# A transformer layer with a seven-product down projection: stored rows return earlier, sums and sample copies stand at other places

### Which function is being tuned?

```python
def gathered_attention(q, k, v, idx, valid):          # DSA: 8 query heads, 2 kv heads
    ks, vs = gather(k, idx), gather(v, idx)
    qg = q.reshape(B, Q, KVH, H // KVH, Dh)
    s = jnp.einsum('bqhgd,bqnhd->bqhgn', qg, ks) * Dh ** -0.5
    p = jax.nn.softmax(jnp.where(valid[:, :, None, None, :], s, -jnp.inf), axis=-1)
    return jnp.einsum('bqhgn,bqnhd->bqhgd', p, vs)

def post_sublayers(x, mix, ln1_g, ln1_b, w_gate, w_up, w_down, ln2_g, ln2_b):
    h = layer_norm(ALPHA * x + mix, ln1_g, ln1_b)
    f = (jax.nn.silu(h @ w_gate) * (h @ w_up)) @ w_down     # 1024 -> 2816 -> 1024
    return layer_norm(ALPHA * h + f, ln2_g, ln2_b)
```

### What was edited?

Six things change. The rows stored away return in two loads at the end of gate and up instead of one behind the stores of the down projection's first steps, and the last block's activation sums get a place of their own. The weight sums of the down projection are spread over the pieces 3 to 20 (two in four of them), and the activation sums stand after the weight sums of gate and up. The columns of the samples are copied by ScalarE instead of GpSimd. The gain and shift of the last normalisation are loaded at steps 27 and 28, and the sample rows are scaled two steps later. In the sparse attention both heads' halves of the sample queries share one diagonal tile per group, so each logits chunk is one matmul instead of two. Two of the places at which the output weights are split shift.

```diff
--- before.py
+++ after.py
@@ -1694,8 +1694,8 @@
 M_FIRST = 0
 Q_ORDER = [7, 3, 6, 2, 5, NT, 1, 4, 0]
 Q_GROUPS = [(1, 2), (3, 4, 5), (6, 7), (8,)]
-W_ACT = {-1: (0, 1, 2), 3: (3, 4, 5, 6), 6: (7,)}
-W_DVE = {(-1, 0): (0,), (0, 0): (1,), (0, 1): (2,), (3, 0): (3, 4), (3, 1): (5, 6), (6, 1): (7,)}
+W_ACT = {-1: (0, 1, 2), 3: (3, 4), 4: (5, 6), 6: (7,)}
+W_DVE = {(-1, 0): (0,), (0, 0): (1,), (0, 1): (2,), (3, 1): (3, 4), (4, 1): (5, 6), (6, 1): (7,)}
 
 
 def load_dsa_rows(nc, sp, d, c):
@@ -1723,7 +1723,7 @@
         exp_b = tp("dsa_exp_b", [P, 4 * SEQ], F32)
         scales = areas("dsa_scales", [P, 4 * P], F32)
         kT_new = areas("dsa_kT_new", [P, 2, NEW], F32)
-        q_diag = areas("dsa_q_diag", [P, 4, P], F32)
+        q_diag = areas("dsa_q_diag", [P, KV_H, P], F32)
         q_row, k_row = c["q_row"], c["k_row"]
         late = Places(nc, c["after_mix"] + 29696, c["after_k_row"] - 4 * D)
         v_past = late("dsa_v_past", [P, NT, P], F32)
@@ -1883,7 +1883,7 @@
                     continue
                 for a in range(2):
                     col = (2 * a + r) * NEW
-                    last = nc.vector.tensor_scalar(q_diag[part, a::2, col:col + NEW], q[part, a::2, :], SCALE, None, ALU.mult)
+                    last = nc.vector.tensor_scalar(q_diag[part, :, col:col + NEW], q[part, a::2, :], SCALE, None, ALU.mult)
             last.then_inc(q_lo, 1)
 
         def dve_first(dve):
@@ -1925,9 +1925,8 @@
                 pe.wait_ge(late_loaded, 160)
             for k0 in list(range(0, PAST, 512)) + [PAST]:
                 k1 = min(k0 + 512, KEYS_S)
-                for a in range(2):
-                    r = kT_past[:, g, k0:k1] if k0 < PAST else kT_new[:, g, :]
-                    mm = nc.tensor.matmul(out[:, k0:k1], q_diag[:, 2 * g + a, :], r, start=a == 0, stop=a == 1)
+                r = kT_past[:, g, k0:k1] if k0 < PAST else kT_new[:, g, :]
+                mm = nc.tensor.matmul(out[:, k0:k1], q_diag[:, g, :], r, start=True, stop=True)
             return mm
 
         def sample_values(pe, it, k0, kn):
@@ -2261,7 +2260,7 @@
 LATE = 6
 SAMPLES_FROM = 4
 S_OUT = 2 * NB + 3
-S_SCALE = S_OUT + 3
+S_SCALE = S_OUT + 5
 
 
 TILE_ORDER = [1, 2, 3, 0]
@@ -2278,6 +2277,11 @@
 TILE_BY_TILE = [4, 0, 0, 3, 0, 0, LATE]
 ADDED = [[(0, 1), (4, 0), (4, 1)], [(0, 0)], [(0, 1)], [(4, 1)], [(0, 1)], [(4, 0), (4, 1)], [(4, 0)]]
 STEPS = 7 * NB
+T_TWICE = (5, 9, 13, 17)
+T_OF = {}
+for _m in range(3, 2 * NB - 1):
+    _n = sum(len(x) for x in T_OF.values())
+    T_OF[_m] = range(_n, _n + 1 + (_m in T_TWICE))
 
 
 def wide(s):
@@ -2379,6 +2383,7 @@
         for s in range(2):
             w_hi.append(high(f"w_hi{s}", [P, KH, P], F32R))
             w_lo.append(high(f"w_lo{s}", [P, KH, P], F32R))
+        mixed_at = high.at
         mixed = {n: high(f"w_{n}", [P, KH, P], F32) for n in ("S1", "S2", "S3", "S4")}
         gated_at = high.at
         gated = high("gated", [P, 2, 2, PART], F32)
@@ -2404,7 +2409,8 @@
             [raw_at, b11 + 4 * size, raw_at + 4 * KD * 2 * P, t2 + 10 * size])]
         kept_at = c["rows_at"] + 4 * 4 * D
         t_parts = [Places(nc, x, x + 4 * D)(f"down_t{i}", [P, 4, 2 * P], F32) for i, x in enumerate((kept_at, kept_at + 4 * D))]
-        s_parts = Places(nc, kept_at + 8 * D, kept_at + 16 * D)("down_s", [P, 4, 4 * P], F32)
+        s_parts = [Places(nc, kept_at + 8 * D, kept_at + 16 * D)("down_s", [P, 4, 4 * P], F32),
+                   Places(nc, mixed_at, mixed_at + 8 * D)("down_s_last", [P, 4, 4 * P], F32)]
         at = Places(nc, gated_at, spare_at)
         gain, shift = at("ln2_gain", [P, D], F32), at("ln2_shift", [P, D], F32)
         a_pair = Places(nc, sums_at, c["after_mix"])("act_sample_pair", [P, NF, 2 * NEW], F32R)
@@ -2495,20 +2501,24 @@
 
             def store_s(b):
                 sp.wait_ge(s_summed, 4 * (b + 1))
-                sp.dma_start(d["down_a"][A_AT["S1"]:A_AT["S4"] + 1, b].rearrange("i p n -> p i n"), s_parts[:, :, :])\
+                sp.dma_start(d["down_a"][A_AT["S1"]:A_AT["S4"] + 1, b].rearrange("i p n -> p i n"),
+                             s_parts[b == NB - 1][:, :, :])\
                     .then_inc(s_stored, 16)
 
             def load_t(n):
                 if n < 2:
                     sp.wait_ge(rows_moved, 16)
                 else:
-                    sp.wait_ge(t_stored, t_stored_at + 16 * (n - 1))
+                    sp.wait_ge(t_stored, t_stored_at + 16 * t_issued[0])
                 b, at = n // 2, n % 2 * 2 * P
                 for f in range(2):
                     rows = d["w_down"][(2 * b + f) * P:(2 * b + f + 1) * P, :].rearrange("p (h n) -> p h n", h=2)
                     sp.dma_start(t_parts[n % 2][:, 2 * f:2 * f + 2, :], rows[:, :, at:at + 2 * P]).then_inc(t_loaded, 16)
 
+            t_issued = [0]
+
             def store_t(n):
+                t_issued[0] += 1
                 sp.wait_ge(t_summed, 4 * (n + 1))
                 b, at = n // 2, n % 2 * 2 * P
                 sp.dma_start(d["down_w"][:, b, :, at:at + 2 * P].rearrange("i p n -> p i n"), t_parts[n % 2][:, :, :])\
@@ -2547,39 +2557,35 @@
             sp.wait_ge(h_tr, transposed("T4", 3))
             load(1)
             sp.dma_start(d["kept"].rearrange("t p n -> p t n"), y[:, 4:NT, :]).then_inc(rows_moved, 16)
-            for b in range(NB):
-                if b >= 1:
-                    store_a(b - 1)
-                    store_s(b - 1)
-                load_t(2 * b)
-                if b >= 1:
-                    store_t(2 * b - 1)
-                if b < NB - 1:
-                    load(2 * b + 2)
-                else:
-                    load_step(0)
-                load_t(2 * b + 1)
-                store_t(2 * b)
-                if b < NB - 1:
-                    load(2 * b + 3)
+            for m in range(NM):
+                if m % 2 == 0 and m:
+                    store_a(m // 2 - 1)
+                    store_s(m // 2 - 1)
+                for n in T_OF.get(m, ()):
+                    store_t(n)
+                for n in T_OF.get(m + 1, ()):
+                    load_t(n)
+                if m + 2 < NM:
+                    load(m + 2)
+            sp.wait_ge(s_stored, s_stored_at + 16 * (NB - 1))
+            sp.dma_start(y[:, 6:NT, :], d["kept"][2:4].rearrange("t p n -> p t n")).then_inc(rows_moved, 16)
+            sp.wait_ge(t_stored, t_stored_at + 16 * NM)
+            load_step(0)
+            sp.dma_start(y[:, 4:6, :], d["kept"][0:2].rearrange("t p n -> p t n")).then_inc(rows_moved, 16)
             for s in range(1, 6):
                 load_step(s)
             store_a(NB - 1)
             load_step(6)
             store_s(NB - 1)
             load_step(7)
-            store_t(NM - 1)
-            sp.wait_ge(t_stored, t_stored_at + 16 * NM)
-            sp.wait_ge(s_stored, s_stored_at + 16 * NB)
-            sp.dma_start(y[:, 4:NT, :], d["kept"].rearrange("t p n -> p t n")).then_inc(rows_moved, 16)
-            sp.wait_ge(a_stored, 48 * NB)
-            sp.dma_start(gain[:, :], d["ln2_g"].partition_broadcast(P)).then_inc(ln_loaded, 16)
-            sp.dma_start(shift[:, :], d["ln2_b"].partition_broadcast(P)).then_inc(ln_loaded, 16)
-            stored = {S_SCALE + 2: (NT, 0)}
             for s in range(8, STEPS):
                 load_step(s)
-                if s in stored:
-                    store_rows(*stored[s])
+                if s == S_OUT + 2:
+                    sp.dma_start(gain[:, :], d["ln2_g"].partition_broadcast(P)).then_inc(ln_loaded, 16)
+                elif s == S_OUT + 3:
+                    sp.dma_start(shift[:, :], d["ln2_b"].partition_broadcast(P)).then_inc(ln_loaded, 16)
+                elif s == S_SCALE + 5:
+                    store_rows(NT, 0)
             for i in range(4):
                 store_rows(i, 1 + i)
             for i, t in enumerate(LN_ROUND[1][:2]):
@@ -2828,6 +2834,13 @@
                     act.wait_ge(u3_done, m)
                 nc.scalar.copy(two(p1[:, :]), area("X")).then_inc(p1_copied, 1)
 
+            def keep_samples(b):
+                act.wait_ge(times_up, 3 * b + 3)
+                act.wait_ge(c11_done, b + 1)
+                nc.scalar.copy(
+                    a_s[:, 2 * b:2 * b + 2, :].rearrange("p f (h c r) -> p (f h) c r", h=2, c=2),
+                    gated[:, :, :, :].rearrange("p f h (c r) -> p (f h) c r", c=2)[:, :, :, 2 * P:PIECE]).then_inc(s_kept, 1)
+
             for x in EARLY:
                 highs(*x)
             split(0)
@@ -2859,7 +2872,9 @@
                     if n + 2 < NP:
                         split(n + 2)
                     if m % 2 == 0:
-                        if q == 4:
+                        if q == 0:
+                            keep_samples(m // 2 - 1)
+                        elif q == 4:
                             silu(m // 2, "C11", 0)
                         elif q == 5:
                             silu(m // 2, "C22", 1)
@@ -2883,7 +2898,9 @@
 
             for s in range(STEPS):
                 split_step(s)
```

(29 more changed lines are left out.)

### What did one profiled run look like?

How to read it: one execution, slowest core, us unless ns; L and a number is a source line. 1 busy time by engine, 2 the same in 40 slices (tenths; PEclk the granted TensorE clock), 3 DMA queues, 4 the chain that set the end, 5 groups by cost and what they waited for, 6 DMA issues and landing times.

```text
span 1458.8 us, 23800 instructions
## 1 busy us (share of the span) xinstructions
PE 1388.5 (95%) x8997; PEld 1233.1 (85%) x8997; DVE 986.1 (68%) x1783; ACT 693.4 (48%) x1252; POOL 546.7 (37%) x584
## 2 busy tenths in 40 slices
PE   7999999999999999999989999999999996999997
PEld 7869999987877777787789999999999994778886
DVE  3369998758885988657855555655665565847487
ACT  4468989537774888611242222322222232525331
POOL 3521534622331022323555665566656651000012
PEclk9999999999999999999999999999999998899999
DMA  6102232268834311421124345445533468738453
GB/s 233 49 11 64 63 103 74 73 156 207 215 95 118 74 38 50 154 82 31 42 104 160 122 136 166 138 152 167 165 120 120 139 203 299 279 104 275 171 171 147
DMA packets 141282, 192.27 MB, mean 132 GB/s; under 512 B 21240, under 2 KB 99032, under 8 KB 141168
## 3 DMA queue, kind: packets, MB, share of 16 engines
q1 hardware_dynamic: 141168, 190.75, 42.0%
HBM read 134.59 MB, written 46.15 MB: 124 GB/s over the span
## 4 chain that ended last, share of the span: by engine, by line
PE 36%; POOL 9%; DVE 4%; issue 4%; DMA 3%; ACT 1%; SPq 0%; POOLq 0%; DVEq 0%; ACTq 0%
PE ffn L2636 19%; PE ffn L2157 6%; POOL w_lo L2909 4%; POOL gated L2923 3%; PE ffn L2735 3%; PE ffn L2737 3%; PE ffn L2736 3%; DMA down_raw<-in_w_down 1%; DVE down_lo L3001 1%; DMA kept_rows<-rows 1%; POOL act_sample L2916 1%; DMA gate_raw<-in_w_gate 1%; DMA down_raw<-down_w 1%; DVE rows L3128 1%; PE ffn L2610 1%
## 5 line engine op out<-in xcount | busy, mean ns | idle before, releaser
L2909 POOL TENSOR_TENSOR w_lo<-w_S,w_hi 128x512 fp32r<-128x512 f32 x88 | 124.2, 1412 | 99.1 <-ACT w_hi L2791 99.1
L2636 PE MATMUL ffn<-h_T_hi,w_hi 128*128 128x264 f32 x704 | 145.5, 287 | 7.2 <-POOL w_lo L2909 5.5
L2882 ACT CAST down_hi<-down_raw 128x1024 fp32r<-128x1024 f32 (+1 forms) x77 | 89.6, 1173 | 121.2 <-DMA down_raw<-in_w_down 47.9
L2636 PE MATMUL ffn<-h_T_lo,w_hi 128*128 128x264 f32 x704 | 143.6, 285 | 0.0
L2636 PE MATMUL ffn<-h_T_hi,w_lo 128*128 128x264 f32 x704 | 142.9, 283 | 0.0
L2791 ACT CAST w_hi<-w_S 128x512 fp32r<-128x512 f32 x88 | 54.7, 622 | 176.1 <-PE ffn L2636 174.7
L3001 DVE TENSOR_TENSOR down_lo<-down_raw,down_hi 128x1024 fp32r<-128x1024 f32 (+1 forms) x77 | 106.5, 1401 | 43.2 <-ACT down_hi L2882 42.3
L2735 PE MATMUL ffn<-down_hi 128*128 128x512 f32 x308 | 122.1, 396 | 12.9 <-DVE down_lo L3001 12.9
L2061 POOL TENSOR_TENSOR ln_rstd<-ln_var_eps,ln_power 128x1 f32<-128x1 f32 (+1 forms) x18 | 26.3, 1459 | 279.6 <-DVE ln_var_eps L2041 151.2
L2737 PE MATMUL ffn<-down_hi,down_lo 128*128 128x512 f32 x308 | 121.6, 395 | 0.0
L2736 PE MATMUL ffn<-down_lo,down_hi 128*128 128x512 f32 x308 | 121.5, 395 | 0.0
(11 more groups left out here) (412 smaller groups left out, 3985.5 us busy)
## 6 DMA issues: line engine op xcount, KB each, us to landing
down_raw<-down_a SPq DMA_DIRECT2D x77, 256.0 KB, 3.6
gate_raw<-in_w_gate SPq DMA_DIRECT2D x11, 1024.0 KB, 6.1
up_raw<-in_w_up SPq DMA_DIRECT2D x11, 1024.0 KB, 5.8
down_t<-in_w_down SPq DMA_DIRECT2D x44, 256.0 KB, 5.1
down_w<-down_t SPq DMA_DIRECT2D x22, 512.0 KB, 3.3
down_a<-down_s SPq DMA_DIRECT2D x11, 1024.0 KB, 5.0
down_raw<-in_w_down SPq DMA_DIRECT2D x22, 512.0 KB, 5.4
down_raw<-down_w SPq DMA_DIRECT2D x44, 256.0 KB, 4.2
```

What stands on the lines that cost most here:

```text
L2636: mm = nc.tensor.matmul(pp[:, bank[to] + ch, 0:PIECE], l, x[name][:, k, ch * PIECE:(ch + 1) * PIECE], start=opens and k == 0 and i == 0, s ...
L2882: nc.scalar.copy(hs[:, 0:n], raws[s % RAWS][:, 0:n]).then_inc(hi_done, 1)
L2909: nc.gpsimd.tensor_tensor(w_lo[n % 2][:, :, :], weight(m, SCHEME[q][0]), f32(w_hi[n % 2][:, :, :]), ALU.subtract).then_inc(w_lo_done, 1)
```

### How long did it take before?

| | |
|---|---|
| time, median of 3 | 1461.19 us (1460.46 to 1461.37) |
| profiled execution | 1460.61 us, span 1458.8 us, mean granted clock 0.990 |
| TensorE matmul busy | 1388.5 us (95%) |
| VectorE, ScalarE, GpSimd busy | 986.1, 693.4, 546.7 us |
| 780 to 1110 us, in gate and up | PE busy 325.58 of 330 us |
| 1260 to 1390 us, in the down projection | PE busy 130 of 130 us |
| load issued at 1227.84 us (down_raw<-in_w_down) | 12.45 us in the chain |
| w_hi<-w_S (ScalarE), w_lo<-w_S,w_hi (GpSimd) | 0.62 and 1.4 us each |

### What was predicted before the run?

TensorE was taken as the bound nearly everywhere; -13.5 - 3.5 + 2.5 + 2 = -12.5 us gave 1448.7 us. Predicted was 1448.5 us, 8 times in 10 between 1443.5 and 1454.5.

### Faster or slower?

Run time went up by 1.5%.

The changed kernel takes 1483.85 us (median of 4, 1481.04 to 1486.45) where the kernel before takes 1461.28 us in the same comparison (1460.46 to 1463.27): a ratio of 1.0149, with a 95% interval of 1.0136 to 1.0162. It is 22.6 us slower. The profiled execution took 1481.04 us, with a span of 1479.1 us and a mean granted clock of 0.986.

The account below looks back on a forecast made before the run.

Parts of the forecast that it names:

- the sums at other places: Weight and activation sums moved to other places: said to cost VectorE the same and find slack, no term in the sum.
- ScalarE's wait for GpSimd: Slower case: 1.5 us in each block (15 us), plus 5 us back through full DMA queues, about 1467 us; slower: 0.03.
- The copy on ScalarE: Gate and up, sample columns: rounding plus a short copy replace GpSimd's 0.76 us; 0.2 to 0.3 us more per block, 2.5 in ten.
- The down projection: Stored rows return earlier, scale and shift rows later: 11.4 us of TensorE wait and about 2 us of clock won, -13.5.
- a new wait: Last block: ScalarE rounds step 3 only after GpSimd's product, ending at 1207.1 us; about 2 us of new TensorE wait.
- The sample logits: Sparse attention: half of the logits matmuls go, in a stretch where TensorE has no gap; about 3.5 us won.

### Why was the prediction wrong?

The kernel was forecast 12.5 us faster, at 1448.5 us, and is 22.6 us slower.

**The main cause.** In gate and up one engine, SyncE, issues every load and store in a fixed order. The change puts in front of the load of the next weights a wait for a second weight sum in four of the pieces, and in every piece a wait for the landing of the store just issued, with the loads of the next sums' inputs behind that wait. In the first piece with a second sum the load was issued 7.6 us behind ScalarE's copy of the next piece's first product instead of 6.7 us ahead of it. There VectorE waited 12.33 us for the weights and TensorE 6.68 us behind VectorE. TensorE's four such waits add up to 24.7 us, and gate and up grew from 473.9 to 507.7 us. The loss is all in these four blocks, which last 39.5 us longer together than four blocks of before, while the others last no longer. With the weights' load moved ahead of those waits, the changed kernel took 1451.31 us instead of 1483.85; with nothing but a late load in four pieces, the kernel before took 1478.73 us instead of 1462.59.

**The step that failed** is the sentence that the sums at other places "cost VectorE the same and find slack", which put this term at nothing. It looked at VectorE's work, which is indeed no more (258.9 us busy in gate and up, 273.8 before), and not at what SyncE does around it. The diff showed it: the load stands behind `store_t` and `load_t`, as it did before, but `load_t`, which waits for the landing of the stores issued so far, used to stand ahead of the piece's store, and so waited only for one issued a piece earlier. Now it stands between the store and the load and waits for the store just issued; and in four pieces there are two stores. The trace of before shows what there was to lose:

```profile
878.57 0.68 DVE L2995 TENSOR_TENSOR w_S<-up_raw 128x512 f32<-128x512 f32 x1
```

The load was issued at 863.42 us and up loads took 5.8 us to land (median), so VectorE first read the weights some 9 us after they were there. In the changed kernel the load came 14.3 us later and took 3.8 us longer to land (9.59 against 5.8). Of these 18.1 us TensorE lost 6.7 at the first stall, and the other 11.4 were slack.

**The strongest way to the other side was named wrongly.** The prediction saw the risk in ScalarE's wait for GpSimd, at 15 us, and gave slower a chance of 0.03. (Its sum for that case is nearer 1466 than 1467 us; nothing hangs on it.) The copy on ScalarE does cost time once the loads are early, 6.9 us where 2.5 were forecast for ten blocks, so this term was too small: 0.5 us in a block with one weight sum and 0.6 to 2.1 us in one with two, where 0.2 to 0.3 were forecast. But with the late loads the copy put back on GpSimd gave no gain (1488.17 us against 1483.85).

**The down projection came out as forecast.** The forecast was 13.5 us won, by the stored rows returning earlier, and 2 us lost to a new wait. The stretch from its first product to the end went from 258.1 to 246.2 us, 11.9 us less. TensorE's wait for the low part fell from 12.9 to 2.8 us, and the new wait in front of step 3, behind ScalarE's copy, is 1.59 us of that. No run moved the rows' return alone, so its share among the changes is read from the traces and not shown by an experiment; the kernel before with nothing but late loads still had the wait, 13.2 us.

**The sample logits gave half of what was forecast.** Half of the matmuls went, and from the first of them to the first output product there were 22.1 us instead of 25.3, 3.2 us less where 3.5 were forecast. But from there to the first matmul of gate and up on the operand h_T it took 112.1 us instead of 110.5, so 1.6 us of the gain remain. The windows around the start of the output projection, before and then after (columns as above):

```profile
610.00:615.00 5.00, 4.78 (x31) 3.81 (x30) 3.03 (x9) 1.42 (x3) 1.17 (x2) 1.00 0.00 0
615.00:620.00 5.00, 3.71 (x16) 3.11 (x17) 0.66 (x3) 1.05 (x1) 2.49 (x2) 1.00 0.53 170
```

```profile
610.00:615.00 5.00, 2.88 (x12) 2.06 (x11) 2.35 (x9) 1.05 (x1) 2.48 (x4) 0.94 0.17 43
615.00:620.00 5.00, 5.00 (x17) 3.92 (x17) 0.00 (x0) 0.00 (x0) 1.42 (x1) 0.72 0.96 332
```

TensorE has the longer gap after (2.88 of 5 us busy), and its granted clock falls to 0.72 just as the output products begin. The 1.6 us go with that fall, which is not there in every execution: from the first output product to the first gate product, which starts some 9.5 us ahead of the one on h_T, it took 102.5 to 102.6 us in the four profiles of kernels with the new logits whose clock fell to between 0.66 and 0.72 there, and 101.0 us, as before, in the two whose clock stayed at 1.00. So the logits' own term was about right, and half of it was lost to the clock in this profile.

**Without late loads the rest of the change is a gain in gate and up.** With the weights' load early and the samples copied by GpSimd, gate and up took 467.8 us, 6.1 us less than in the kernel before (4.5 us less if counted from the first gate product, as the clock fell in between in this profile). That kernel differs from before in gate and up by the places of the sums and by SyncE's order; which of the two gives the gain was not separated. Its blocks with one weight sum last 40.9 us, 0.8 us less than before, and the four with two last 42.4 us, 0.7 us more.

**What late loads do to their own duration.** The median landing of an up load went from 5.8 us before to 8.2 us after. The late load at 871.30 us, issued 1.2 us behind 512 KB of sum inputs and 0.65 us ahead of three activation stores, took 9.59 us. The one at 867.22 us, issued behind the stores of both sums but with the inputs 3 us behind it, took 6.29 us. The one put late into the kernel before, with three activation stores 0.4 us behind it and no inputs ahead, took 5.75 us. So it is the inputs just ahead that go with the slow landing, and not the stores behind; why, no run shows. The Trainium skill says in "DMA: Bandwidth & Descriptors", section "Issuing engines are not separate DMA queues", that all transfers run on the same 16 engines and interleave; the 9.59 us fit that, though the 5.75 us show that not every neighbour stretches a load.

### What carries over to other kernels?

Where one queue issues everything in order, each wait in it is paid by all that stands behind, so a load that the bounding engine needs soon belongs ahead of every store that waits for a result and of every wait for a landing. Here that alone was worth 32.5 us. When work is moved on an engine, look up two times for each buffer that moves with it: when its load can now be issued, and when it is first read; the difference less the landing time is the slack that the move may use. Then follow the work to the block that the bounding engine waits for, and do not count the idle time of the engine in between: VectorE waited 3.05 us in one kernel with late loads and 12.33 us in the other, and in both the gated block came 6 us after the weights were first read.

### What did the runs show of the hardware?

A stall costs more than its own length. Windows of the changed kernel around the stall that ended at 887.04 us:

```profile
880.00:885.00 5.00, 0.36 (x4) 0.15 (x2) 3.94 (x7) 0.00 (x0) 0.00 (x0) 0.91 0.13 45
885.00:890.00 5.00, 2.96 (x13) 2.99 (x14) 4.90 (x8) 1.76 (x3) 1.52 (x1) 0.50 0.56 210
890.00:895.00 5.00, 5.00 (x40) 5.00 (x39) 1.50 (x3) 1.30 (x3) 1.29 (x1) 0.91 0.49 155
895.00:900.00 5.00, 5.00 (x43) 5.00 (x42) 0.71 (x1) 2.16 (x4) 2.59 (x2) 1.00 0.76 243
```

The granted clock was 0.50, the 1.2 GHz level, when TensorE began again at 887.04 us. It reached the 2.4 GHz level at about 890.9 us, within the third window: pairs of matmuls last 0.64 us up to 890.70 us and 0.40 us from 891.04 us on. Over the whole of gate and up TensorE's idle time grew by 25.1 us (14.1 to 39.2) and its busy time by 8.7 us (459.8 to 468.4) for the same number of matmuls, together the 33.8 us by which the stage grew. The granted clock of the stage fell from 0.99 to 0.97. The Trainium skill says in "TensorE: Matmul & The Clock Gate", section "What's actually happening", that the array falls to 1.2 GHz when idle and is let up to 2.4 GHz by activity; the trace agrees, with 0.50 after an idle time of 6.68 us.

In the down projection the same happens the other way: idle time fell by 9.0 us and busy time by 2.9 us (236.0 to 233.0), with the granted clock at 0.99 instead of 0.95, together the 11.9 us.
